# Hybrid short-conv / S5 block: the last quarter of u in two groups of 128 features, with the weights stationary

**Trace summary.** How to read it: one execution, slowest core, us unless ns; L and a number is a source line. 1 busy time by engine, 2 the same in 40 slices (tenths; PEclk the granted TensorE clock), 3 DMA queues, 4 the chain that set the end, 5 groups by cost and what they waited for, 6 DMA issues and landing times.

```text
span 287.7 us, 5007 instructions; the slowest of 8 cores (281.7 to 287.7 us)
## 1 busy us (share of the span) xinstructions
PE 259.0 (90%) x1916; PEld 145.8 (51%) x1916; DVE 152.0 (53%) x261; ACT 88.3 (31%) x146; POOL 153.4 (53%) x325
## 2 busy tenths in 40 slices
PE   0589999899999999899999999999999997788880
PEld 0164565572364646564664633645999643232210
DVE  0197784680300399914999571507992149921003
ACT  1386588420412600371102105437200223003300
POOL 0488888699989998999989808910000000000000
PEclk9979999999999999999999999999999999979996
DMA  5999999847987838278999899999789999999942
GB/s 140 302 338 308 333 340 339 279 133 204 311 296 252 253 99 288 88 260 282 300 343 251 286 251 293 356 329 336 269 237 298 329 316 294 333 337 324 357 174 74
DMA packets 21960, 78.63 MB, mean 273 GB/s; under 512 B 2608, under 2 KB 2736, under 8 KB 21936
## 3 DMA queue, kind: packets, MB, share of 16 engines
q1 hardware_dynamic: 21488, 77.87, 84.5%
q10 hardware_dynamic: 448, 0.45, 0.5%
HBM read 77.78 MB, written 0.52 MB: 272 GB/s over the span
## 4 chain that ended last, share of the span: by engine, by line
PE 56%; DMA 13%; DVE 13%; POOL 12%; issue 3%; ACT 1%; DVEq 0%; ACTq 0%; POOLq 0%
PE psum L1075 16%; PE psum L1092 14%; DMA w_raw<-weights 10%; PE psum L1103 8%; PE psum L1135 5%; POOL prep L438 5%; DVE prod L885 3%; POOL prep L456 3%; DMA par<-small 3%; PE psum L1139 3%; PE psum L1246 3%; PE psum L1234 2%; DVE halves L887 2%; POOL prep L444 1%; PE psum L1220 1%
## 5 line engine op out<-in xcount | busy, mean ns | idle before, releaser
L1092 PE MATMUL psum<-hx,w_hi 128*128 128x512 f32 x192 | 50.5, 412 | 2.6 <-ACT hx L555 1.5
L1135 PE MATMUL psum<-w_raw,h_own 128*32 128x512 f32 x256 | 41.7, 611 | 9.9 <-DMA w_raw<-weights 9.9
L841 DVE TENSOR_TENSOR w_lo<-w_raw,w_hi 128x1024 fp32r<-128x1024 f32 x16 | 24.3, 1522 | 45.8 <-ACT w_hi L571 45.5
L1075 PE MATMUL psum<-w_raw,h_own 128*64 128x512 f32 x192 | 45.4, 602 | 0.0
L1092 PEld LDWEIGHTS psum<-hx,w_hi 128*128 128x128 f32 x192 | 35.6, 194 | 18.8 <-ACT w_hi L571 5.2
L1139 PE MATMUL psum<-w_raw,h_halo 128*32 128x512 f32 x128 | 31.5, 605 | 0.0
L571 ACT ACTIVATE w_hi<-w_raw 128x1024 fp32r<-128x1024 f32 x16 | 16.8, 1054 | 39.9 <-DMA w_raw<-weights 36.3
L885 DVE TENSOR_TENSOR prod<-v_sb,b_nat 128x512 f32<-128x512 f32 x16 | 18.4, 1189 | 14.7 <-ACT v_sb L664 14.4
L1092 PE MATMUL psum<-hx,w_lo 128*128 128x512 f32 x96 | 24.5, 394 | 1.0 <-DVE w_lo L841 1.0
L656 ACT ACTIVATE lam_t<-psum 128x512 f32<-128x512 f32 x16 | 9.3, 596 | 46.9 <-PE psum L1234 46.9
L1075 PEld LDWEIGHTS psum<-w_raw,h_own 128*64 128x64 f32 x192 | 12.1, 136 | 19.9 <-issue 19.6
(11 more groups left out here) (187 smaller groups left out, 398.0 us busy)
## 6 DMA issues: line engine op xcount, KB each, us to landing
w_raw<-weights SPq DMA_DIRECT2D x136, 512.0 KB, 9.3
xs<-window SPq DMA_DIRECT2D x8, 512.0 KB, 14.9
b_nat<-b_in SPq DMA_DIRECT2D x1, 512.0 KB, 16.7
c_nat<-c_in SPq DMA_DIRECT2D x1, 512.0 KB, 11.0
x_res<-own SPq DMA_DIRECT2D x1, 512.0 KB, 16.4
g_post<-norm_post_g SPq DMA_DIRECT2D x2, 256.0 KB, 17.0
result<-x_res SPq DMA_DIRECT2D x2, 128.0 KB, 2.5
result<-x_res ACTq DMA_DIRECT2D x2, 128.0 KB, 3.2
```

The costliest lines, as they stand in the source:

```text
L841: tt(w_lo[BUFFER[i]][:, :], w_raw[BUFFER[i]][:, :], w_hi[n % HI][:, :].bitcast(F32), sub).then_inc(w_lo_ready, 1)
L1075: ins = pe.matmul(psum[h * OWN:(h + 1) * OWN, bank, :], left, raw[:, h * N:(h + 1) * N], start=first, stop=last)
L1092: ins = pe.matmul(psum[:, U_BANK + m, :], (lo if w_part else hi)[:, at:at + P], hx[:, k, h_part, :], start=k == 0 and not h_part and not w ...
L1135: pe.matmul(psum[at:at + QTOK, bank, :], h_own[:, k, q * QTOK:(q + 1) * QTOK], raw[:, h * N:(h + 1) * N], start=k == 0, stop=k == KT - 1)
```

**Old kernel.**

- median of 3 runs: 289.37 us
- the profiled execution: 289.51 us, span 287.7 us (slowest core; the eight cores 281.7 to 287.7)
- TensorE busy: 259.0 us, 90%, x1916
- VectorE busy: 152.0 us, 53%
- ScalarE busy: 88.3 us, 31%
- GpSimd busy: 153.4 us, 53%
- weight loads: 136 of 512.0 KB, 9.3 us from issue to landing (median)
- HBM: 272 GB/s over the span

**Task.**

```python
h = rms_norm(x, norm_pre_g)                       # x: 1 x 512 x 2048, float32
proj = h @ w_in                                   # w_in: 2048 x 6144
b_gate, c_gate, v, z_conv = jnp.split(proj[..., :4 * D_CONV], 4, axis=-1)
u, z_ssm = jnp.split(proj[..., 4 * D_CONV:], 2, axis=-1)
y_conv = b_gate * causal_dwconv(c_gate * v, conv_w, conv_b) * silu(z_conv)
y_ssm = s5_branch(u, ...)    # per group of 16 features: bu = B u, scan over the tokens with
                             # complex decay, y = Re(C s) + D u, gelu, y * sigmoid(y @ w_glu + b_glu)
y_ssm = y_ssm * silu(z_ssm)
mix = jnp.concatenate([y_conv, y_ssm], axis=-1)
x = x + rms_norm(mix @ w_out, norm_post_g)
```

**Change tried.** The last quarter of u becomes two groups of 128 features (GROUPS 3 and 4). All of u now has the weights as the stationary side: 96 matmuls of 128x512 in the last quarter in place of 192 of 128x256. Each of the two groups has two units with 8 k tiles each, where a unit of the other quarters has 4 k tiles of 256 features. Both groups are turned by transposes (uP), and bu, v, the scan's pieces, y and gelu run once for each group. The u units stand at 87, 88, 90, 91 in place of 88 to 91, other u and GLU units move by one to three places, jobs and the orders on VectorE and ScalarE are placed anew. The buffers under hx come free when every unit that reads their k tile is done.

```diff
@@ -48,15 +48,15 @@
 UQ = 4
 UN = DS // QUARTERS
 KINDS = ((0, 0), (1, 0), (0, 1))
-U_PRODUCTS = [(h, w, c, t) for h, w in KINDS for c in range(UQ) for t in range(NTILE)]
-U_STEP = len(U_PRODUCTS) // UQ
-UT_PRODUCTS = [(h, w, c, m) for h, w in KINDS for c in range(UQ) for m in range(JQ)]
-UT_STEP = len(UT_PRODUCTS) // UQ
-TURNED = (0, 1, 2)
+GROUPS = ((0, 0, 2), (1, 0, 2), (2, 0, 2), (3, 0, 1), (3, 1, 1))
+UPARTS = [4 if nj == 2 else 2 for _, _, nj in GROUPS]
+U_PRODUCTS = {nj: [(h, w, c, m) for h, w in KINDS for c in range(2 * UQ // nj) for m in range(nj)] for nj in (1, 2)}
+U_STEP = len(U_PRODUCTS[1]) // UQ
+U_ORDER = ((0, 0), (0, 1), (0, 2), (0, 3), (1, 0), (1, 1), (1, 2), (1, 3), (2, 0), (2, 1), (2, 2), (2, 3), (3, 0), (3, 1), (4, 0), (4, 1))
 CHUNKS = ("c", "v", "b", "zc", "zs")
 COL = {"b": 0, "c": DC, "v": 2 * DC, "zc": 3 * DC, "u": 4 * DC, "zs": 4 * DC + DS}
-U_AT = (1, 5, 8, 13, 15, 26, 33, 39, 51, 56, 62, 77, 88, 89, 90, 91)
-G_AT = (102, 103, 108, 109, 112, 115, 116, 117)
+U_AT = (1, 6, 9, 13, 15, 24, 32, 39, 50, 58, 64, 77, 87, 88, 90, 91)
+G_AT = (104, 106, 109, 110, 112, 115, 116, 117)
 STREAM = [(c, k, 0) for c in CHUNKS for k in range(KT)]
 N_TOP = len(U_AT) + len(STREAM)
 STREAM += [("out", k, half) for k in range(JT) for half in range(2)]
@@ -70,8 +70,7 @@
 def unit_of(i):
 
     if i in U_AT:
-        n = U_AT.index(i)
-        return "u", n // UQ, n % UQ
+        return ("u", *U_ORDER[U_AT.index(i)])
     if i in G_AT:
         return "g", G_AT.index(i), 0
     return STREAM[i - sum(at < i for at in U_AT) - sum(at < i for at in G_AT)]
@@ -85,7 +84,7 @@
 
 
 RAW = RING + MORE
-_free = [0] * RING + [U_AT[(QUARTERS - 1) * UQ + k // UQ] + 1 for k in range(MORE)]
+_free = [0] * RING + [1 + max(i for i, (n, part) in zip(U_AT, U_ORDER) if k * UPARTS[n] // KT == part) for k in range(MORE)]
 BUFFER, FREE_AT, FILL = [], [], []
...
-BU_BANK = (3, 4, 4, 4)
-BU_SLOTS = ((0, 1, 2), (0, 1, 2, 3), (0, 1, 2, 3), (0, 1, 2, 3))
+BU_BANK = (3, 4, 4, 4, 4)
+BU_SLOTS = ((0, 1, 2), (0, 1, 2, 3), (0, 1, 2, 3), (0, 1, 2, 3), (0, 1, 2, 3))
...
-    (116, "uP", (2, 0), 2), (116, "uP", (2, 1), 1), (117, "lam", (3, 0), 2), (119, "v", (2, 0), 3),
-    (119, "v", (2, 1), 0), (119, "uT", 2, 1), (119, "lam", (3, 1), 3), (119, "lam", (3, 2), 0),
-    (122, "lam", (3, 3), 1), (123, "bu", 2, -1), (143, "v", (3, 0), 1), (144, "v", (3, 1), 2), (144, "uT", 3, 3),
...
+    (119, "v", (2, 1), 0), (119, "lam", (3, 1), 3), (120, "uT", 2, 1), (120, "lam", (3, 2), 0),
+    (122, "lam", (3, 3), 1), (125, "bu", 2, -1), (131, "uP", (3, 0), 0), (132, "y", 2, 1), (133, "uP", (3, 1), 1),
+    (137, "uT", 3, 2), (137, "v", (3, 0), 3), (140, "bu", 3, -1), (140, "uP", (4, 0), 0), (140, "uP", (4, 1), 1),
+    (141, "v", (4, 0), 0), (141, "uT", 4, 2), (142, "y", 3, 1), (147, "turn", "zs", 2), (152, "bu", 4, -1),
+    (163, "y", 4, 2), (165, "turn", "g", 1),
...
+    ("lo", 13), ("piece", (2, 3)), ("piece", (2, 4)), ("piece", (2, 5)), ("piece", (2, 6)), ("piece", (2, 7)),
+    ("y", 2), ("lo", 14), ("uP", (3, 0)), ("lo", 15), ("piece", (3, 0)), ("piece", (3, 1)), ("piece", (3, 2)),
+    ("piece", (3, 3)), ("piece", (3, 4)), ("piece", (3, 5)), ("uP", (4, 0)), ("piece", (3, 6)), ("piece", (3, 7)),
+    ("y", 3), ("turn", "zs"), ("piece", (4, 3)), ("piece", (4, 0)), ("piece", (4, 4)), ("piece", (4, 1)),
+    ("piece", (4, 2)), ("piece", (4, 5)), ("piece", (4, 6)), ("piece", (4, 7)), ("y", 4), ("gated", 0),
...
+    ("hi", 13), ("hi", 14), ("u", 3), ("uP", (3, 1)), ("hi", 15), ("v", (3, 0)), ("decay", 3), ("uT", 3), ("u", 4),
+    ("uP", (4, 1)), ("chunk", 4), ("uT", 4), ("v", (4, 0)), ("turn", "zs"), ("gelu", 0), ("gelu", 1), ("gelu", 2),
...
@@ -249,7 +253,11 @@
     r_t = region(TABLES)
     xs, _ = place("xs", [P, KT, SEQ], F32, r_t)
     lam_t, n = place("lam_t", [P, 2, QT, P], F32, r_t)
+    r_lam = n
     lam, n = place("lam", [P, 2, QT, P], F32, n)
+    late_sin, late = place("late_sin", [P, 2, QT, OWN], F32, r_lam)
+    late_prod, late = place("late_prod", [P, QT // 2, NTILE, 2, H], F32, late)
+    assert late <= n
     turn = [None] * TURNS_KEPT
     turn[0], n = place("turn0", [P, 2, QT, OWN + 1], F32, n)
     turn[1], n = place("turn1", [P, 2, QT, OWN + 1], F32, n)
...
@@ -570,29 +593,18 @@
                 act.wait_ge(w_lo_ready, n - HI + 1)
             act.activation(w_hi[n % HI][:, :], w_raw[BUFFER[i]][:, :], ACT.Copy).then_inc(w_hi_ready, 1)
 
-        def take_u(r):
-
-            act.wait_ge(units_done, LAST[f"u{r}"] + 1)
-            act.wait_ge(norms_ready, 1)
-            if r in TURNED:
-                for what, n in ACT_ORDER[:ACT_ORDER.index(("u", r))]:
-                    if what == "chunk":
-                        await_made(act, "turn", TOKEN_CHUNKS[n])
-                for m in range(JQ):
-                    act.activation(u_raw[:, m, :], psum[:, U_BANK + m, :], ACT.Copy).then_inc(u_raw_taken, 1)
-                return
-            if r:
-                await_made(act, "v", (r - 1, 1))
-                await_made(act, "uT", r - 1)
-            src = psum[:, U_BANK:U_BANK + 2, :].rearrange("p b (t n) -> p (b t) n", n=UN)
-            for t in range(2 if r == QUARTERS - 1 else NTILE - 1):
-                act.activation(u_prior[:, t, :], src[:, t, :], ACT.Copy, scale=stats[:, 4, t:t + 1]).then_inc(u_taken, 1)
-            if r < QUARTERS - 1:
-                t = NTILE - 1
-                act.activation(u_prior[0:OWN, t, :], src[0:OWN, t, :], ACT.Copy,
-                               scale=stats[0:OWN, 4, t:t + 1]).then_inc(u_taken, 1)
-                act.activation(u_own[OWN:, :], src[OWN:, t, :], ACT.Copy,
-                               scale=stats[OWN:, 4, t:t + 1]).then_inc(u_taken, 1)
+        def take_u(n):
+
+            _, j0, nj = GROUPS[n]
+            act.wait_ge(units_done, LAST[f"u{n}"] + 1)
+            for what, m in ACT_ORDER[:ACT_ORDER.index(("u", n))]:
+                if what == "chunk" and m % 2 in raw_slots(n):
+                    await_made(act, "turn", TOKEN_CHUNKS[m])
+                if what == "u":
+                    for half in range(2):
+                        await_made(act, "uP", (m, half))
+            for m, slot in enumerate(raw_slots(n)):
+                act.activation(u_raw[:, slot, :], psum[:, U_BANK + j0 + m, :], ACT.Copy).then_inc(u_raw_taken, 1)
 
         def take_chunk(n):
 
...
-        def share_u():
-
-            r = QUARTERS - 1
-            dve.wait_ge(units_done, LAST[f"u{r}"] + 1)
-            await_made(dve, "v", (r - 1, 1))
-            await_made(dve, "uT", r - 1)
-            src = psum[:, U_BANK + 1, :].rearrange("p (t n) -> p t n", n=UN)
-            ts(u_prior[:, 2, :], src[:, 0, :], stats[:, 4, 2:3], mult).then_inc(u_shared, 1)
-            ts(u_prior[0:OWN, 3, :], src[0:OWN, 1, :], stats[0:OWN, 4, 3:4], mult).then_inc(u_shared, 1)
-            ts(u_own[OWN:, :], src[OWN:, 1, :], stats[OWN:, 4, 3:4], mult).then_inc(u_shared, 1)
+        def share_u(n):
+
+            _, j0, _ = GROUPS[n]
+            bank, taken, _ = await_made(dve, "uP", (n, 0))
+            await_prior_read(dve, n)
+            src = bank[:, 0:(NTILE - 1) * P].rearrange("p (t m) -> p t m", m=P)
+            norm = stats[:, 4, 0:NTILE - 1].unsqueeze(2).to_broadcast([P, NTILE - 1, P])
+            tt(u_prior[:, 0:NTILE - 1, j0 * P:(j0 + 1) * P], src, norm, mult).then_inc(taken, 1)
 
         def over_h(a):
             return a.unsqueeze(2).to_broadcast([P, NQ, H])
...
@@ -869,64 +891,74 @@
             link(ts(x_, x_, -0.5, mult, 1.5, add))
             tt(inv, inv, x_, mult).then_inc(norms_ready, 1)
 
-        def quarter(r, piece):
-
+        def quarter(n, piece):
+
+            r, j0, nj = GROUPS[n]
+            late = nj == 1
             u = turn[r % TURNS_KEPT]
-            cos, sin = u[:, 0, :, 0:OWN], u[:, 1, :, 0:OWN]
-            qs = slice(r * QT, (r + 1) * QT)
+            own_q, nq = slice(4 * j0, 4 * (j0 + nj)), 4 * nj
+            cos, sin = u[:, 0, own_q, 0:OWN], u[:, 1, own_q, 0:OWN]
+            qs = slice(r * QT + 4 * j0, r * QT + 4 * (j0 + nj))
+            products = late_prod[:, :, :, :, :] if late else prod[:, :, :, :, :]
+            turned_by_sin = late_sin if late else by_sin
             if piece < 2:
                 c = piece
-                if c == 0 and r:
-                    await_made(dve, "y", r - 1)
-                for n in range(2):
-                    await_taken(dve, "v", (r, n))
+                if late:
+                    await_made(dve, "lam", (r, 3))
+                elif c == 0 and n:
+                    await_made(dve, "y", n - 1)
+                for m in range(1 if late else 2):
+                    await_taken(dve, "v", (n, m))
                 for half in range(2):
-                    by = b_nat[:, half ^ c, qs, :].unsqueeze(2).to_broadcast([P, QT, NTILE, H])
-                    ins = tt(prod[:, :, :, half, :], v_sb[:, half, :, :, :], by, mult)
+                    by = b_nat[:, half ^ c, qs, :].unsqueeze(2).to_broadcast([P, nq, NTILE, H])
```

(73 more changed lines are left out.)

**Effect.** New time over old: 1.0261, so slower.

The changed kernel takes 295.56 us (median of four runs) beside 289.21 us for the kernel before on the same chip: the ratio is 1.0261, with a 95% interval of 1.0221 to 1.03. It is slower by 2.6%. The ratio is one of fast runs alone (one of the four of the kernel before was slow, at 319.3 us), and it is not the quotient of the two medians, which is 1.022. In the profiled executions all eight cores are slower: their spans go from 281.7 to 287.7 us up to 287.0 to 294.1 us.

A forecast was written before the change was run, and what follows sets the result against it. The prediction took the weight loads, starved of buffers during the last quarter of u, to set the end. It summed 289.4 + 5.0 + 1.2 - 1.8 to near 293.8 us and predicted 293.5 us, between 289.0 and 297.5 us.

The forecast's parts named there:

- the matmuls give nothing: Last quarter of u on TensorE: 192 of 256 columns take 23.22 us, 96 of 512 columns 22.9 us, so no gain.
- the eight transposes cost 1.02 us: Last quarter of u on TensorE: eight more transposes were to add 1.02 us.
- the last scan gets shorter: Last DVE work: shorter and partly moved ahead, shrinking its wait on TensorE, but that is idle time under the loads.
- the loads fall behind by 3.1 loads: Weight loads during the last quarter of u: later-freed buffers under hx leave them 3.1 loads behind, worth 5.0 us.
- the jobs add 1 to 1.5 us: Inside the last quarter's units: the y job and transposes placed there add 1 to 1.5 us to the lag.
- 8.8 loads: Loads in the last-quarter stretch: 3.4 queued at 202, two from ring buffers near 212, 3.4 after 219.8; 11.9 before.
- the queue (3.4 loads): Start of the last-quarter stretch: 3.4 loads counted as still queued at 202 us.
- nothing behind makes it up: Behind the last quarter of u: the lag stays, since the loads already run at 306 to 325 GB/s.
- the new orders at the start: Start of the kernel: new orders may give back 1 to 2 us, as TensorE has little idle time there.
- the 1.8 us that the sum took off: Term of the forecast sum for the new orders at the start: minus 1.8 us.
- The strongest way to the other side: Shorter last DVE chain and earlier start, loads less short of buffers than counted: 286.5 us; no separate chance given.

**Why the forecast had the cause and not the size.**

**The cause, shown from both sides.** The changed kernel is slower because the split makes every unit pair of the last quarter read all 16 k tiles of hx (the tokens), so that eleven of the twenty load buffers, which lie in the same memory, come free late: eight after the third unit of u and three after the fourth, instead of four, four and three after the first three. The weight loads then have nowhere to write, and they are what sets the end. Put into the kernel before and nothing else changed, the late release alone took it from 288.6 to 296.4 us (+2.9%). Taken out of the changed kernel, with all its instructions left in (the second group's matmuls then read other k tiles than theirs, and its u is wrong), it brought 295.6 down to 288.2 us, a ratio of 0.997 to the kernel before. Nothing else of the change is needed to explain the loss.

**Forecast: the matmuls give nothing (23.22 against 22.9 us), and the eight transposes cost 1.02 us.** Right in its effect: the kernel before with stationary weights and without the split took 288.60 us, a ratio of 1.0004. The product itself was a little better than forecast there, 22.0 us, and the transposes took 1.06 us.

**Forecast: the last scan gets shorter, but its gain is idle time under the loads.** Right. Before, TensorE waited 2.50 us for VectorE ahead of the last y; in the changed kernel that wait is gone, and the end came later. With the early release it is 1.10 us, and the time is that of the kernel before.

**Forecast: the loads fall behind by 3.1 loads, 5.0 us, and the jobs add 1 to 1.5 us.** This is the step that was mis-sized. The late release alone, in the kernel before and without any of the jobs, cost 4.3 loads and 7.7 us. In the changed kernel, beside the same kernel with the early release, it cost 5.3 loads, 7.3 us by the medians and 8.3 us by the ratios, where the forecast had about 6.2 us with the jobs. Between 202 and 225.2 us the forecast counted 8.8 loads; the changed kernel moved 3.29 MB there (23.2 us at 142 GB/s), 6.3 loads. Two things were mis-sized.

- The stretch without new buffers. From the first matmul of the last quarter to the end of its third unit the kernel before takes 17.4 us, the changed one 21.1 us: the bu, y and transposes now stand inside, with 0.78 us of waiting for VectorE and a unit of zs. The forecast had 16 to 18 us, from 202 to 218.3 or 220. With one job alone, the third quarter's y, moved behind the last unit of u, the stretch was 1.7 us shorter, and the kernel took 293.8 us. The forecast also fixed the queue (3.4 loads) at clock time 202, while the changed kernel starts this stretch at 195.5 us on its slowest core. The queue had moved by then and was empty when the forecast began to spend it: 76 GB/s from 202.3 to 209.2 us, a single load. This is nearly all of the gap between 8.8 and 6.3, as the two loads after that came as counted, and 3.2 moved after the release where 3.4 were forecast. Some of it was work done early: with the rates summed from the start on, the changed kernel's slowest core is about 2 loads ahead of that of the kernel before at 202 us, and 3.4 behind at 225.2.
- The restart of a dry queue. The forecast lets the loads run again at full rate from 219.8 us, 1.5 us after its end of the third unit (218.3), which makes 3.4 loads by 225.2. The release came sooner, at 216.6 us, and yet only 3.2 loads had moved by 225.2 (8.6 us at 197 GB/s); at 1.61 us a load that is 3.4 us lost and not 1.5. In the kernel before with the late release it is 2.8 us: 2.6 loads in the 7.0 us from 218.2 us on (194 GB/s).

**Forecast: nothing behind makes it up.** Right, within about 1 us (5.3 loads are worth 8.6 us, and 7.3 to 8.3 us were measured). Behind the stretch the loads run at 300 to 379 GB/s, in stretches of 8 to 16 us, up to 280 us; the last one released TensorE at 285.9 us instead of 278.9.

**Forecast: the new orders at the start give back 1 to 2 us.** TensorE does come to the last unit of the third quarter sooner, at 175.0 us instead of 177.7 on a median core. But it is not given back: nearly the same lead (175.5 us) is in the kernel with the early release, which is only 0.3% faster than the kernel before, with an interval that includes no difference. There the longer stretch eats the lead up, and on core 6 the third unit ends at 217.8 us where it ended at 218.0. So the 1.8 us that the sum took off for it was too much: lead and jobs together gave about 0.7 us (0.3%), if anything. The order of the buffers says why: only 99 of the 136 loads can be issued before the third unit ends (107 with the early release), and on the slowest core of the changed kernel all that were allowed had moved by 212.6 us. A lead of TensorE counts for the time only as far as it brings a release forward.

**The sum.** Forecast 293.5 us, measured 295.6: in the range, but beyond the 2% line, behind which the forecast saw a chance of 0.30. Both misses, the lag too small and the lead too large, point the same way. The strongest way to the other side, that the loads are less short of buffers than counted, was wrong: they were shorter.

The Trainium skill, "DMA: Bandwidth & Descriptors", section "Rules for kernel authors", advises to issue a DMA early and to wait for it late, so that its fixed cost overlaps. The kernel with the early release shows that more than a fixed cost can hang on it: the same instructions, eleven loads allowed some 7 to 14 us sooner, 7.3 us less time by the medians.

**What to carry to other kernels.**

When load buffers are overlaid on a tensor that is still read, the order of the reads is part of the load schedule: ask of every regrouping when each slice is read for the last time, and count the loads that can be issued until then from the moment the last free buffer is handed out, not by the clock of the old kernel. A stretch in which the computing engine shows 100% and the loads show a rate far under their usual one is a debt; if the chain ends in loads, it is paid at the end, here nearly in full. To settle it, change the release alone in the old kernel, and undo it alone in the new one.

**What the hardware showed that was not expected.**

**The restart of a dry queue.** With the buffers released at 216.6 us, the slowest core of the changed kernel issued the next load at 216.8 us and moved nothing until 218.8 us; its loads are at 160 GB/s between 219 and 220 us and at 324 from 220 us on. The loads of all eight cores had run dry at their releases, and the first traffic came 1.0 to 2.4 us behind them. The kernel before with the late release does the same: its third unit ends at 218.2 us, and the first traffic comes at 219.6.

```profile
218.10:219.10 1.00, 1.00 (x11) 1.00 (x10) 0.00 (x0) 0.00 (x0) 0.00 (x0) 1.00 0.00 0
219.10:220.10 1.00, 1.00 (x10) 1.00 (x10) 0.00 (x0) 0.00 (x0) 0.00 (x0) 1.00 0.27 37
220.10:221.10 1.00, 1.00 (x11) 1.00 (x10) 0.00 (x0) 0.00 (x0) 0.00 (x0) 1.00 0.96 274
```

The Trainium skill, "DMA: Bandwidth & Descriptors", section "Anatomy of one DMA — SWDGE (gpsimd) path", puts the fixed cost of one DMA on that path, setup and completion together, at about 2.0 us. The loads here are issued from the SP queue, and the rows show only the part up to the first traffic, so they are not a test of that number.

**Cores of one die at a granted clock of 0.81.** In the changed kernel with the y job moved behind u, all four cores of one die (4 to 7) ran between the levels of 1.2 and 2.4 GHz, at 0.81 of the full clock, from 250 to 276 us, busy nearly all the time, and their spans (287.7 to 291.1 us) were no longer than those of the other die (287.8 to 292.8 us). Core 6, 287.7 us:

```profile
262.00:276.00 14.00, 14.00 (x54) 4.88 (x52) 1.39 (x2) 2.80 (x5) 0.00 (x0) 0.81 1.00 344
```

TensorE is busy for all 14.00 us there, while the loads move at 344 GB/s. In the kernel with the late release the 24 output matmuls at 0.81 took 7.54 us, 0.31 us each, where they take 0.22 us each at full clock (40 in 8.80 us). Why one die is granted less in one kernel's profile and not in another's was not tried.
